# Token split of a hybrid encoder at 162 outputs a core in place of 164

### Which function is being tuned?

```python
# layer 0: mixer is the convolution module, layer 1: windowed attention, |t-s| <= 128
h = x @ w_pw1 + b_pw1;  a, gate = split(h);  h = a * sigmoid(gate)
h = depthwise_conv(h, w_dw, b_dw)            # 31 taps along the tokens
mix = silu(layer_norm(h)) @ w_pw2 + b_pw2
...
mix = softmax_with_sink(q @ k.T - slope * dist) @ v @ w_o      # 16 heads, 4 of k and v
...
x = layer_norm(ALPHA * x + mix)              # after the mixer of either layer
f = (silu(g) * u) @ w_down                   # g, u = split(depthwise_conv(x @ w_up)), 3 taps, F = 2752
x = layer_norm(ALPHA * x + f)
```

### Which lines change?

A core now owns 162 outputs, so 164 tokens are computed in the second layer, 422 in the first and 452 as the convolution's input. The six whole cores of the long request then hold 972 tokens, and the core that is shared by both requests takes 52 of the long one in place of 40. The norms of the first layer stay in four tiles of 106, that is 424 tokens: the last two are filled with zeros once (`spare_zeroed`), they are turned and normalised with the rest, and the key and value products still run over 424. The second layer's norms have two tiles of 82. The number of keys, 340, stays.

```diff
--- before.py
+++ after.py
@@ -41,18 +41,19 @@
 SLOPES = [2.0 ** (-8.0 * (h + 1) / NH) for h in range(NH)]
 FAR = 1.0e35
 
-OUT = 164
+OUT = 162
 NQ = OUT + 2
 T = NQ + 2 * WINDOW + 2
+TURNED = -(-T // 4) * 4
 TG = T + 2 * PAD
 Q0 = WINDOW + 1
 QT = NQ // 2
-KEYS = QT + 2 * WINDOW + 1
+KEYS = QT + 2 * WINDOW + 2
 KCH = -(-KEYS // 3)
 CHUNKS = [(j * KCH, min(KCH, KEYS - j * KCH)) for j in range(3)]
-TS0, NT0 = T // 4, 4
+TS0, NT0 = TURNED // 4, 4
 TS1, NT1 = QT, 2
-assert 2 * FR == P and KEYS % 2 == 0 and T == 4 * TS0 and 1 + QT + KEYS <= T and TG <= 512
+assert 2 * FR == P and KEYS % 2 == 0 and TURNED <= TG and 1 + QT + KEYS <= TURNED and TG <= 512
 
 
 GAP_OUT = SEQ - PROMPT_CORES * OUT
@@ -166,12 +167,12 @@
             acc = sb("conv_sums", [P, 4, T], where=a)
             tap_out = sb("conv_tap_products", [P, 2, T], where=a)
             pool_acc = sb("conv_sums_by_pool", [P, 2, T], where=a)
-            conv_act = sb("conv_silu", [P, KT, T], where=a)
+            conv_act = sb("conv_silu", [P, KT, TURNED], where=a)
             diag = sb("tap_diagonals", [P, PE_BEFORE[KT], P], where=a)
         with ExitStack() as a:
             qT = sb("q_t", [P, KT, NQ], where=a)
-            kT = sb("k_t", [P, 2, T], where=a)
-            vT = sb("v_t", [P, 2, T], where=a)
+            kT = sb("k_t", [P, 2, TURNED], where=a)
+            vT = sb("v_t", [P, 2, TURNED], where=a)
             V = sb("v_rows", [KCH, 6, NKV * HD], where=a)
             probs = sb("probs", [QT, AHEAD, GROUP, KEYS + 1], where=a)
             heads = sb("heads", [P, GROUP * QT], where=a)
@@ -186,7 +187,7 @@
         WH = sb("w_hi", [P, RING, PIECE], F32R)
         WL = sb("w_lo", [P, RING, PIECE], F32R)
         y_tok = sb("y_tokens", [TS0, NT0, D])
-        y_feat = sb("y_features", [P, 2, T])
+        y_feat = sb("y_features", [P, 2, TURNED])
         gate = sb("gate", [P, 2, T])
         up = sb("up", [P, 2, T])
         up_sum = sb("up_sums", [P, 4, NQ])
@@ -264,6 +265,7 @@
         stats_taken = sem("y_block_stats_taken")
         var_ready = sem("variances_ready")
         zeros_set = sem("zeros_set")
+        spare_zeroed = sem("tokens_past_the_last_zeroed")
         half_set = sem("minus_one_half_set")
         rstd_ready = sem("one_over_deviations_ready")
         shift_ready = sem("minus_mean_over_deviation_ready")
@@ -408,6 +410,7 @@
             pool.memset(zeros[:], 0.0).then_inc(zeros_set, 1)
             pool.memset(minus_half[:], -0.5).then_inc(half_set, 1)
             pool.memset(ones[:], 1.0).then_inc(ones_set, 1)
+            pool.memset(y_feat[:, :, T:TURNED], 0.0).then_inc(spare_zeroed, 1)
             pool.dma_start(mask_row[:], mask_dram[0:1, :]).then_inc(mask_row_landed, 16)
 
             def low(p):
@@ -694,6 +697,7 @@
                 pe.matmul(bank[tile_bank[g]][:, 0:TG], ones[:], closed[:], start=c > 0, stop=False)
 
             pe.wait_ge(zeros_set, 1)
+            pe.wait_ge(spare_zeroed, 1)
             stay_warm(WARM_AT_START)
 
             for c in range(KT):
@@ -723,7 +727,7 @@
             turn_in(0, KT - 1)
             turn_out(0, first_tiles(G_PW2, B_PW2, T, x_at(0, T), X_SPLITS[0]))
             projection(1, G_PW2, B_PW2, T, x_at(0, T), ffn_first(0, T))
-            ffn(0, T, first_tiles(G_K, B_K, T, x_at(0, T), X_SPLITS[2]))
+            ffn(0, T, first_tiles(G_K, B_K, TURNED, x_at(0, TURNED), X_SPLITS[2]))
 
 
             def turn_values(ch):
@@ -791,7 +795,7 @@
                             mm.then_inc(inverses_spread, 1)
 
             for j in range(2):
-                tile(G_V + j, [(B_V + j, 0, KT)], T, x_at(0, T))
+                tile(G_V + j, [(B_V + j, 0, KT)], TURNED, x_at(0, TURNED))
             for c in range(KT):
                 def rows_between(k):
                     if k in (4, 6) and k // 2 - 2 < len(ROWS_AT[c]):
@@ -1054,7 +1058,7 @@
             for j in range(4):
                 high(B_K + j + LEAD)
                 act.wait_ge(w_used, B_K + j + 1)
-                act.activation((kT, vT)[j // 2][:, j % 2, :], bank[tile_bank[G_K + j]][:, 0:T], ACT.Copy).then_inc(kv_kept, 1)
+                act.activation((kT, vT)[j // 2][:, j % 2, :], bank[tile_bank[G_K + j]][:, 0:TURNED], ACT.Copy).then_inc(kv_kept, 1)
             def exponents(q, r):
                 for s in range(2):
                     gi = 2 * q + s
@@ -1333,7 +1337,7 @@
                 dve.wait_ge(sums_joined, c + 1)
                 if c >= 2:
                     dve.wait_ge(y_turned, c - 1)
-                dve.tensor_tensor(y_feat[:, c % 2, :], acc[:, 2 * (c % 2), :], bank[TURN_OUT[c % 2]][:, 0:T], ALU.add
+                dve.tensor_tensor(y_feat[:, c % 2, 0:T], acc[:, 2 * (c % 2), :], bank[TURN_OUT[c % 2]][:, 0:T], ALU.add
                                   ).then_inc(y_ready, 1)
 
             def glu_in_bank(c):
```

### Where does the old version spend its time?

How to read it: one execution, slowest core, us unless ns; L and a number is a source line. 1 busy time by engine, 2 the same in 40 slices (tenths; PEclk the granted TensorE clock), 3 DMA queues, 4 the chain that set the end, 5 groups by cost and what they waited for, 6 DMA issues and landing times. The chain is left out here.

```text
span 762.8 us, 11530 instructions; the slowest of 8 cores (759.2 to 762.8 us)
## 1 busy us (share of the span) xinstructions
PE 741.1 (97%) x4272; PEld 661.2 (87%) x4272; DVE 422.8 (55%) x959; ACT 412.4 (54%) x723; POOL 415.7 (54%) x272
## 2 busy tenths in 40 slices
PE   8999999999999999999999999999999899999996
PEld 5887874897899999999999999979748799999994
DVE  4889999826633333333330001081665788788654
ACT  5676677524444444444442223255774587888552
POOL 0699985554955555555545554547502565554650
PEclk9999999999999999999999999999999999999998
DMA  9513211142243333333334334405502477777661
GB/s 256 163 59 88 78 56 55 33 141 77 59 134 111 111 111 110 111 111 113 110 96 140 116 98 108 134 28 145 160 29 81 142 209 232 237 243 253 208 223 36
DMA packets 28827, 95.41 MB, mean 125 GB/s; under 512 B 3215, under 2 KB 5649, under 8 KB 28772
## 3 DMA queue, kind: packets, MB, share of 16 engines
q1 hardware_dynamic: 28740, 94.68, 41.1%
q0 software_dynamic: 32, 0.00, 0.0%
HBM read 93.98 MB, written 0.68 MB: 124 GB/s over the span
## 5 line engine op out<-in xcount | busy, mean ns | idle before, releaser
L417 POOL TENSOR_TENSOR w_lo<-raw_pieces,w_hi 128x1024 fp32r<-128x1024 f32 (+1 forms) x137 | 323.1, 2363 | 270.2 <-ACT w_hi L833 269.7
L833 ACT ACTIVATE w_hi<-raw_pieces 128x1024 fp32r<-128x1024 f32 x176 | 181.3, 1034 | 86.8 <-PE bank L536 52.8
L534 PE MATMUL bank<-x_hi_lo,w_hi 128*128 128x424 f32 (+1 forms) x504 | 181.8, 361 | 0.0
L535 PE MATMUL bank<-x_hi_lo,w_hi 128*128 128x424 f32 (+1 forms) x504 | 180.8, 359 | 0.0
L536 PE MATMUL bank<-x_hi_lo,w_lo 128*128 128x424 f32 (+1 forms) x504 | 180.7, 358 | 0.0
L539 PE MATMUL bank<-x_hi_lo,w_hi 128*128 128x332 f32 x413 | 115.0, 349 | 1.3 <-POOL w_lo L417 1.0
L534 PEld LDWEIGHTS bank<-x_hi_lo,w_hi 128*128 128x128 f32 x504 | 94.8, 188 | 5.7 <-issue 1.4
L540 PE MATMUL bank<-x_hi_lo,w_lo 128*128 128x166 f32 x413 | 99.4, 241 | 0.0
L535 PEld LDWEIGHTS bank<-x_hi_lo,w_hi 128*128 128x128 f32 x504 | 95.0, 189 | 4.1
L536 PEld LDWEIGHTS bank<-x_hi_lo,w_lo 128*128 128x128 f32 x504 | 94.7, 188 | 4.0
L539 PEld LDWEIGHTS bank<-x_hi_lo,w_hi 128*128 128x128 f32 x413 | 77.9, 189 | 6.8 <-issue 6.2
(11 more groups left out here) (123 smaller groups left out, 1131.6 us busy)
## 6 DMA issues: line engine op xcount, KB each, us to landing
raw_pieces<-pieces SPq DMA_DIRECT2D x160, 512.0 KB, 3.7
raw_pieces<-pieces SPq DMA_DIRECT2D x16, 384.0 KB, 3.6
x_now<-x_t SPq DMA_DIRECT2D x8, 227.0 KB, 7.2
raw_pieces<-pieces SPq DMA_DIRECT2D x4, 256.0 KB, 6.4
y_t<-x_now SPq DMA_DIRECT2D x8, 83.0 KB, 3.1
mask_sb<-token_mask SPq DMA_DIRECT2D x1, 227.0 KB, 4.1
dist_sb<-distance SPq DMA_DIRECT2D x1, 220.5 KB
tables_sb<-tables SPq DMA_DIRECT2D x1, 216.5 KB, 4.0
```

The source lines that it names most:

```text
L417: pool.tensor_tensor(WL[:, p % RING, 0:n], raw[:, p % RAW, 0:n], WH[:, p % RING, 0:n].bitcast(F32), ALU.subtract).then_inc(w_lo[False], 1)
L534: pe.matmul(out, wh, x[:, 0], start=first, stop=False)
L535: pe.matmul(out, wh, x[:, 1], start=False, stop=False)
L833: act.activation(WH[:, p % RING, 0:n], raw[:, p % RAW, 0:n], ACT.Copy).then_inc(w_hi, 1)
```

### How long did it take before?

| | before |
|---|---|
| time, median of 3 runs | 765.31 us (764.91 to 768.69) |
| the profiled execution | 764.41 us, span 762.8 us on its slowest core |
| spans of the eight cores | 759.2 to 762.8 us |
| TensorE matmul busy | 741.1 us, 97% of the span |
| VectorE, ScalarE, GpSimd busy | 422.8, 412.4, 415.7 us |
| granted TensorE clock, mean of a core | 0.996 to 0.999 of full speed |
| read from HBM by the core | 93.98 MB, 124 GB/s over the span |

### Faster or slower?

Run time went down by 0.61%.

The changed kernel takes 761.10 us, median of 6 runs (760.77 to 762.39), where the kernel before took 765.31 us, median of 5: 4.2 us less. The ratio is 0.9939 (95% interval 0.9927 to 0.9951).

What follows compares the result with a forecast made beforehand. TensorE was taken to bound the kernel nearly everywhere. Gains of 1.6 + 0.35 + 1.2 + 0.3 = 3.4 us, less a little for late weight pieces, gave 762.2 us, within 760.4 to 764.8.

Steps and rivals of the forecast that it cites:

- The price of a column: TensorE's matmuls: 206 over 454 and 192 over 424 both give 0.454 ns a column, so pace goes with width.
- the wide products of the first layer: First layer: 584 blocks of 424 tokens, three matmuls each, lose two columns: 3,504 columns, 1.6 us.
- The 192 ns: First layer, window called down-projection: TensorE busy 100 of 100 us, 520 matmuls started, one per 192 ns.
- The convolution stage: 128 blocks of 454 columns lose 768 columns, 0.35 us; VectorE, busy 85 of 90 us, also gets smaller operations.
- the taps: Tap products, taken together with the weighing of values: an estimated 0.3 us gained.
- the step that failed: Second layer's pairs: only the wide matmul's four columns count, 648 times 1.8 ns, 1.2 us gained.
- late weight pieces: Second layer, pulling 228 GB/s of weights: where a piece comes late, that gain is lost; a little taken off.
- the weight load: Second layer's pair takes 0.26 us, 498 columns would need 0.226; the weight load is taken to hold the pair.
- The memset: Start of the kernel: zeroing the two spare tokens comes before the first weights land and costs nothing.
- the slower way: Convolution: VectorE's taps 8% longer, 85 us becoming 92, time near 769 us; chance of slower by over 0.5% 0.08.
- The sum: Whole kernel: 1.6 + 0.35 + 1.2 + 0.3 = 3.4 us, a little off for late pieces, 762.2 us forecast.

### Why the prediction came close, and which of its steps missed

The main cause of the gain is that TensorE has fewer columns to compute in products that follow one another back to back. Of the 3.3 us that the mean core gained between the two traces, 2.4 lie ahead of the second layer's feed-forward (it begins at 607.55 us before, at 605.11 after), where nearly every product is two or four columns narrower. With the first layer's second pointwise product and up-projection 16 columns wider, on TensorE alone, these stretches grew by 8.1 us, 0.415 ns a column. At that price the 3,504 columns that the second pointwise product and the feed-forward of the first layer lost are 1.45 us, and these stages gave 1.38. The second cause is the end of the kernel, 0.74 us, which goes with the byte length of the output rows. Of the convolution's 0.73 us the 768 columns that its wide products lost would be 0.3 at the same price; what the rest is was not tested.

*The price of a column.* The forecast divided start distances by widths and took 0.454 ns. That puts a constant part of each matmul on its columns; the measured slope is 0.415, one cycle of 2.4 GHz, at a granted clock of 1.00. The step said 1.6 us for the wide products of the first layer; the second pointwise product and the feed-forward gave 0.20 and 1.18. It was a little too large. The 192 ns behind it came from a window that the forecast calls the down-projection; until 392 us it is the up-projection, and 4 of its 520 matmuls turn blocks. The products alone start 193.7 and 192.9 ns apart in the two, so little hangs on it. The Trainium skill, TensorE: Matmul & The Clock Gate, section Back-to-back issue gap, gives the distance of isolated warm matmuls as the columns divided by 2.4 GHz plus 2.5 ns. The slope agrees with 0.415 ns here; the constant does not, as 424 columns start 193 ns apart where that formula makes an estimated 179, and the measurement decides.

*The convolution stage.* The forecast had 0.35 us for its wide products and part of 0.3 for the taps; the stage gave 0.73 us. The gain is there in every trace: 131.5 and 131.6 us in the two traces with 454 columns, 130.2 to 130.8 in the six with 452. Its matmuls became 1.6 ns faster for two columns, not 0.9, and the key and value products, whose width did not change, became faster by 0.13 us as well. Both read x, whose rows are 1,808 bytes apart now and were 1,816; that this is the reason was not tested. There is a rival in the same stage: GpSimd's 53 additions of tap products fell from 1,101 to 1,021 ns each on the slowest cores, by 7% for two columns of 424. Which of these set the stage was not tested either.

*The second layer's feed-forward: the step that failed.* The forecast gave every pair of matmuls of the second layer 1.8 ns, 0.94 us for the 520 blocks of this stage, and took off a little for late weight pieces. The late pieces took most of it: 142.38 us before, 142.31 after. With half of every piece loaded, so that the weights are early, the same change is worth 0.91 us on every core (141.22 against 140.31). How much they kept is known roughly, as the stage scatters: four executions of it in the changed kernel average 141.9 us, which would leave 0.5 us of gain, while the mean core's span over all runs fell by 3.7 us with whole loads and by 4.8 with halved ones, which would leave nothing. That the size came right to 0.03 us is luck in its parts. The forecast counted only the wide matmul's four columns and took the weight load to hold the rest of the pair; of the measured 2.1 ns, 1.7 came after the narrow matmul and 0.4 after the wide one. What holds the pair was not tested. With 16 columns less per product the pairs got 14 ns faster and the stage only 1.7 us shorter, where the pairs alone would have given 6.7.

*The last stores: the term that was missing.* Nothing in the forecast stood for the end of the kernel. The output rows fell from 664 to 656 bytes, and the end got 0.74 us shorter (4.71 to 3.97). With the changed kernel storing 664 bytes again the median core was back at 4.9 us, and with 672 bytes at 3.3, so it is not how long the rows are. It goes with how they fit: 3.3 us at multiples of 32 bytes, 3.8 to 4.2 at multiples of 16 and 4.6 to 5.0 at multiples of 8 (medians of the cores). The Trainium skill, DMA: Bandwidth & Descriptors, section How a descriptor splits into AXI transactions, says that a transfer moves in beats of 32 bytes and that a read which begins off a 256-byte boundary also pays beats for the bytes ahead of it. These are stores, and the runs agree with that rule in part only: an estimate by it, with the output starting on such a boundary, is 25.0 beats for a row on average at 664 bytes and 24.5 at 656 and at 672, so it sets 664 apart but not the other two, between which the runs show half a microsecond or more.

*The memset, VectorE and the slower way.* The zeroing of the two spare tokens, which the forecast put at nothing, cost nothing: the first product starts at 8.0 us on the mean core in both. The strongest way to a slower kernel that the forecast named was VectorE's tap operations becoming 8% longer, as rows of 422 tokens begin at other addresses. It did not come: they took 654 ns before and 650 after. One small cost was not foreseen. With 162 outputs the shares of the tokens end elsewhere, so the strip that GpSimd masks after the second norm went from 41 to 53 columns. There its operations follow one another, and the turning back got 0.15 us longer; that the strip is the reason fits, but no run tests it. The rows of the kernel before and of the changed one (busy us, mean ns):

```profile
L459 POOL TENSOR_TENSOR x_now<-x_now,mask_sb 128x41 f32<-128x41 f32 x7 | 2.6, 375 | 0.0
```

```profile
L462 POOL TENSOR_TENSOR x_now<-x_now,mask_sb 128x53 f32<-128x53 f32 x7 | 2.9, 409 | 0.0
```

*The sum.* 762.2 us was forecast within 760.4 to 764.8, and 761.1 came. The terms added up to 3.4 us, near the 3.3 that the mean core gained between the two traces, but that is luck in part, as two misses cancel in it: most of 0.9 us that the late weights kept, and 0.7 us that the stores gave unasked. The time fell by 4.2, since the slowest core gained more than the mean one: over all runs it was 1.85 us above the median core before (763.5 against 761.65) and 1.35 after (759.5 against 758.15). With halved weights that distance was 0.95 and 0.8, so much of it comes with the late pieces; why it shrank with the change is not shown. The forecast gave a gain over 0.5% a chance of 0.33 and one within 0.5% 0.59; the less likely came, and by little, as the ratio makes it 0.61% with an interval of 0.49 to 0.73.

### What carries over to other kernels?

Price a narrower matmul by the slope between two widths, not by distance over width, and only in stages where nothing else is due at the same time: where weights arrived just in time, a faster TensorE waited longer here (1.6 us on the mean core in place of 1.2). To see which it is, halve the loads and look whether the stage's scatter between cores disappears. Look at the byte length of the output rows, too: in this kernel the last store is on the path and nothing hides it.

### What was not expected of the hardware?

- Stores of 128 partitions with rows of 664, 656 and 672 bytes landed 3.1, 2.4 and 1.7 us after their issue (page medians of the kernel before, the changed one, and the one with 168 columns). In the other executions the pages show 3.0 and 3.2 us at 664 bytes and 1.7 to 2.4 at 656. The longest was as fast as the fastest of these, and from the last block turned back to the end its eight cores agree to 0.05 us.
- The key and value products, 424 columns wide in both kernels, started 193.9 ns apart with rows of x 1,816 bytes apart and 192.3 ns (192.7 with fewer stalls left out) with 1,808. The other products on x, with 422 columns, stood at 192.9 ns with 1,808, so a difference of this size need not come from the width.
- In the second layer's pair the loss of the wide matmul's four columns and the narrow one's two gave 2.1 ns together, 1.7 of it after the narrow one (77.7 to 76.0) and 0.4 after the wide one (187.0 to 186.6); the forecast had put all of it on the wide one.
